# Rotary tables moved behind the value products, and waits, weight splits, copies and row peaks reordered in the stick-breaking, state-space, forgetting and latent layers

## The diff under test

In the cross-attention stage the rotary steps move: on VectorE from before the vx0 copy to between the next two splits and the vx1 copy, on ScalarE to behind the vx1 copy; the last four xa transposes come after the first two tiles of vx0 instead of after the second and fourth. In the stick-breaking layer the transposes of the gain and bias columns come ahead of the second V product, whose copies are waited for only ahead of its first use, a table load moves up, and one split moves behind an output copy. In the state-space layer one VectorE helper moves ahead of another. In the forgetting layer (fox) ScalarE's first query copy comes ahead of the gate work. In the latent layer (mla) the first up-projection waits tile by tile, and copies, peaks and parts of splits change places.

```diff
@@ pe_stick
-    for unit in ("q0", "q1", "k0", "k1", "v0", "v1"):
+    for unit in ("q0", "q1", "k0", "k1", "v0"):
...
         pe_stick_weights(k, j)
+        if j == 1:
+            k.nc.tensor.wait_ge(*k.out_act.by("v1"))
+            k.nc.tensor.wait_ge(*k.out_dve.by("v1"))
         pe_stick_output(k, j - 1)
@@ act_stick (dve_stick: the same move of its split)
-    k.nc.scalar.preload_act_table_set("natural_log_exp_and_others")
...
-        if j in (1, 2, 5, 6):
+        if j in (1, 5, 6):
             act_split(k, 1)
         act_stick_weights(k, j)
         act_stick_output(k, j - 1)
+        if j == 2:
+            act_split(k, 1)
@@ dve_ssd
+        if g < 3 and s == 2:
+            dve_ssd_late(k, g + 1)
         if g and s == 2:
             dve_z_norm(k, g - 1)
-        if g < 3 and s == 2:
-            dve_ssd_late(k, g + 1)
@@ act_fox
+    act_fox_turn(k, 0)
     act_fox_gate(k)
-    act_fox_turn(k, 0)
@@ dve_fox
+    dve_fox_turn_prob(k, 7)
     dve_split_part(k, 0, 3)
-    dve_fox_turn_prob(k, 7)
@@ mla_products
     for g in range(3):
-        pe.wait_ge(*k.lo_made.by("lat", 2))
...
         for kk in range(2):
+            if g == 0:
+                pe.wait_ge(*k.lo_made.by("lat", 1))
...
             pe.wait_ge(*k.out_act.by("mla1"))
+            pe.wait_ge(*k.lo_made.by("lat", 2))
@@ act_mla
+    act_lat_turn_pair(k, 0)
     act_lat_hi(k, 0)
-    act_lat_turn_pair(k, 0)
...
     act_lat_exp(k, 0)
+    act_fox_turn_prob(k, 0, LatPair)
     act_up_queries(k, 0)
-    act_fox_turn_prob(k, 0, LatPair)
@@ dve_mla
+    dve_lat_peaks(k, 0)
     dve_split_part(k, 0, 3)
-    dve_lat_peaks(k, 0)
     dve_fox_normalize(k, 0, LatPair)
+    dve_fox_turn_prob(k, 0, LatPair)
     dve_up_queries(k, 0)
-    dve_fox_turn_prob(k, 0, LatPair)
...
-    dve_split_part(k, 2, 3)
     dve_up_keys(k, 1)
     dve_fox_normalize(k, 2, LatPair)
+    dve_split_part(k, 2, 3)
...
+    dve_lat_peaks(k, 3)
     dve_fox_out(k, 2, LatPair)
-    dve_split_part(k, 1, 3)
-    dve_lat_peaks(k, 3)
...
@@ tensor_program
-    for unit in ("v0", "v1"):
-        pe_bank(k, unit)
-        pe_natural(k, unit, k.X)
+    pe_bank(k, "v0")
+    pe_natural(k, "v0", k.X)
     pe.wait_ge(*k.rows_in.by("mla_kva_norm_2", 4))
     pe_columns(k, "rest", column_tiles(k), k.psum_c)
+    pe_bank(k, "v1")
+    pe_natural(k, "v1", k.X)
...
             take(tiles, 1)
-            if half == 0 and j in (1, 3):
-                pe_turn(k, "xa", range(3 + j, 5 + j))
+            if half == 0 and j < 2:
+                pe_turn(k, "xa", range(4 + 2 * j, 6 + 2 * j))
@@ scalar_program
         act_split(k)
+        if c:
+            act.preload_act_table_set("natural_log_exp_and_others")
         act_copy_out(k, f"v{c}", k.v_n[:, 0:1, 512 * c:512 * c + 512])
...
     act_turn(k, "xa", k.X, col["g_pre_xa"])
-    act_rotary(k)
     act_split(k)
     act_copy_out(k, "vx0", k.vx[:, 0:1, 0:512])
     act_split(k)
     act_copy_out(k, "vx1", k.vx[:, 0:1, 512:1024])
+    act_rotary(k)
     act_split(k)
@@ vector_program
-    for c in range(2):
-        dve_split(k)
-        dve_copy_out(k, f"v{c}", k.v_n[:, 1:2, 512 * c:512 * c + 512])
+    dve_split(k)
+    dve_copy_out(k, "v0", k.v_n[:, 1:2, 0:512])
     dve_columns(k, "rest", column_tiles(k), k.psum_c)
...
+    dve_split(k)
+    dve_copy_out(k, "v1", k.v_n[:, 1:2, 512:1024])
     dve_stick(k)
...
     dve_turn(k, "xa", k.X, col["g_pre_xa"])
-    dve_rotary(k)
     dve_split(k)
     dve_copy_out(k, "vx0", k.vx[:, 1:2, 0:512])
     dve_split(k)
+    dve_rotary(k)
     dve_copy_out(k, "vx1", k.vx[:, 1:2, 512:1024])
```

More of the change, by code:

```diff
@@ L1230, in dve_stick @@
         dve_stick_output(k, j - 1)
+        if j == 2:
+            dve_split(k, 1)
     dve_stick_weights(k, STICK - 1)
@@ L3605, in dve_mla @@
     dve_lat_turn_pair(k, 4)
+    dve_split_part(k, 1, 3)
+    dve_fox_out(k, 3, LatPair)
     dve_split_part(k, 2, 3)
-    dve_fox_out(k, 3, LatPair)
-    dve_split_part(k, 0, 3)
     dve_lat_peaks(k, 4)
     dve_fox_normalize(k, 4, LatPair)
-    dve_split_part(k, 1, 3)
+    dve_split_part(k, 0, 3)
     dve_fox_turn_prob(k, 4, LatPair)
     dve_lat_turn_pair(k, 5)
+    dve_split_part(k, 1, 3)
+    dve_fox_out(k, 4, LatPair)
     dve_split_part(k, 2, 3)
-    dve_fox_out(k, 4, LatPair)
-    dve_split_part(k, 0, 3)
     dve_lat_peaks(k, 5)
@@ L3633, in dve_mla @@
     dve_fox_normalize(k, 7, LatPair)
+    dve_fox_turn_prob(k, 7, LatPair)
     dve_split_part(k, 2, 3)
-    dve_fox_turn_prob(k, 7, LatPair)
     dve_fox_out(k, 7, LatPair)
```

## The computation

```python
def first_block(x, mem, ...):
    h = rms_norm(x, g_pre_mix)
    q, k, v, z, xbc, dt_raw, ga, gs = _split(h @ w_in, IN_SIZES)
    o_att = stick_breaking_attention(q, k, v)          # 16 heads of 64
    o_ssm = ssd_branch(z, xbc, dt_raw, ...)            # Mamba-2, 4 groups
    merged = sigmoid(ga) * (o_att @ w_br_att) + sigmoid(gs) * (o_ssm @ w_br_ssm)
    x = x + rms_norm(merged @ w_mix_out, g_post_mix)
    h = rms_norm(x, g_pre_xa)
    mem_n = rms_norm(mem, g_mem)
    k, v = _split(mem_n @ w_xkv, (1024, 1024))         # K tiles, then V tiles
    q = h @ w_xq
    x = x + rms_norm(softmax(q @ k.T / 16) @ v @ w_xo, g_post_xa)   # 4 heads of 256
    h = rms_norm(x, g_pre_ffn)
    return x + rms_norm(swiglu(h, w_gu, w_down), g_post_ffn)

def second_block(x, mem, positions, ...):
    mem_kv = rmsnorm(mem, mem_norm) @ w_mem_kv
    ang = positions[..., None] * inv_freq              # 16 frequencies
    cos, sin = jnp.cos(ang), jnp.sin(ang)
    for i, mixer in enumerate((fox_mixer, mla_mixer)): # the second takes cos and sin
        p = rmsnorm(x, norm_mix[i]) @ w_mix_in[i]
        o = concatenate([mixer(p[..., :-256], ...), memory_cross(p[..., -256:], ...)])
        x = x + o @ w_out[i]
        x = x + conv_ffn(rmsnorm(x, norm_ffn[i]), ...)
    return x
```

## Where the time went without the edit

| what | value |
|---|---|
| time, median of 3 runs | 1326.37 us (1326.33 to 1327.44) |
| the profiled execution's own time | 1327.2 us |
| span of the profile | 1325.6 us |
| TensorE matmul (PE) busy | 1293.8 us, 98% |
| VectorE (DVE) busy | 978.1 us, 74% |
| ScalarE (ACT) busy | 692.8 us, 52% |
| GpSimd (POOL) busy | 175.6 us, 13% |
| mean DMA rate | 160 GB/s |

### Profiler output for the unedited kernel

One profiled execution on the slowest core, in us unless ns is written; L12 is line 12 of the kernel. 1 busy time (PEld: TensorE's weight loads), 2 busy tenths in 40 slices (PEclk: granted clock), 3 DMA queues, 4 the chain that ended last, 5 costly groups with the idle time before them and its releaser, 6 DMA issues.

```text
span 1325.6 us, 20001 instructions
## 1 busy us (share of the span) xinstructions
PE 1293.8 (98%) x7918; PEld 1125.0 (85%) x7918; DVE 978.1 (74%) x1545; ACT 692.8 (52%) x1016; POOL 175.6 (13%) x242
## 2 busy tenths in 40 slices
PE   8999999999999899999999999999999989999999
PEld 8988999778998798888888878888888867888887
DVE  6456588878646737766666877798888887798888
ACT  5345456544525526743334755655554775555553
POOL 8000030022000000110001231010000160000000
PEclk9999999999999999999999999999999999999999
DMA  9531454522644346466665633266665522366662
GB/s 316 180 119 66 161 180 171 191 64 96 240 158 156 141 150 191 127 192 190 190 199 168 207 126 114 76 197 191 191 190 178 180 70 80 108 195 190 191 200 86
DMA packets 208796, 212.59 MB, mean 160 GB/s; under 512 B 7489, under 2 KB 155923, under 8 KB 208704
## 3 DMA queue, kind: packets, MB, share of 16 engines
q1 hardware_dynamic: 205632, 206.25, 49.5%
q0 software_dynamic: 2480, 4.02, 0.9%
q10 hardware_dynamic: 592, 1.05, 0.2%
HBM read 210.25 MB, written 1.05 MB: 159 GB/s over the span
## 4 chain that ended last, share of the span: by engine, by line
PE 68%; DVE 6%; ACT 3%; issue 1%; DMA 1%; POOL 0%; SPq 0%; DVEq 0%; ACTq 0%
PE psum_b L2200 9%; PE psum_a L2200 9%; PE psum_b L2203 5%; PE psum_a L2203 5%; PE psum_c L529 4%; PE psum_c L530 4%; PE psum_c L531 4%; PE psum_a L529 3%; PE psum_a L531 3%; PE psum_a L530 3%; PE psum_b L529 3%; PE psum_b L531 3%; PE psum_b L530 3%; DVE w_lo L478 1%; PE psum_c L2719 1%
## 5 line engine op out<-in xcount | busy, mean ns | idle before, releaser
L468 ACT ACTIVATE w_hi<-raw 128x2048 fp32r<-128x2048 f32 (+3 forms) x231 | 368.2, 1630 | 24.3 <-PE psum_b L531 12.9
L478 DVE TENSOR_TENSOR w_lo<-raw,w_hi 128x2048 fp32r<-128x2048 f32 (+3 forms) x154 | 342.1, 2238 | 44.7 <-ACT w_hi L468 42.0
L2200 PE MATMUL psum_b<-x,w_hi 128*128 128x512 f32 x528 | 165.6, 395 | 0.0
L2200 PE MATMUL psum_a<-x,w_hi 128*128 128x512 f32 x522 | 164.1, 396 | 0.0
L491 DVE TENSOR_TENSOR w_lo<-raw,w_hi 128x512 fp32r<-128x512 f32 (+1 forms) x159 | 116.3, 734 | 4.1 <-ACT w_hi L468 4.1
L2203 PEld LDWEIGHTS psum_b<-x,w_lo 128*128 128x128 f32 x528 | 99.2, 188 | 23.2
L2203 PEld LDWEIGHTS psum_a<-x,w_lo 128*128 128x128 f32 x522 | 98.1, 188 | 22.8
L2282 POOL CAST ffn_hidden_hi<-ffn_h 128x256 fp32r<-128x256 f32 x66 | 51.2, 775 | 485.1 <-DVE ffn_h L2269 330.2
L2238 ACT ACTIVATE ffn_pre<-ffn_both,cols 128x256 f32<-128x256 f32 x88 | 50.3, 602 | 113.0 <-DVE ffn_both L2250 113.0
L529 PE MATMUL psum_c<-w_hi,ffn_hidden_hi 128*128 128x512 f32 x264 | 103.5, 392 | 0.6 <-DVE ffn_hidden_lo L2274 0.5
L2203 PE MATMUL psum_b<-x,w_lo 128*128 128x256 f32 x528 | 103.7, 278 | 0.0
(11 more groups left out here) (552 smaller groups left out, 3034.1 us busy)
## 6 DMA issues: line engine op xcount, KB each, us to landing
raw<-in_ffn_w_up_dram SPq DMA_DIRECT2D x88, 512.0 KB, 5.1
raw<-in_w_in_dram SPq DMA_DIRECT2D x39, 1024.0 KB, 5.8
raw<-in_w_gu_dram SPq DMA_DIRECT2D x44, 512.0 KB, 5.1
raw<-in_ffn_w_down_dram SPq DMA_DIRECT2D x44, 512.0 KB, 3.5
raw<-in_w_down_dram SPq DMA_DIRECT2D x22, 512.0 KB, 3.3
raw<-in_w_br_ssm_dram SPq DMA_DIRECT2D x8, 1024.0 KB, 5.2
raw<-in_w_xkv_dram SPq DMA_DIRECT2D x8, 1024.0 KB, 5.8
raw<-in_w_out_dram SPq DMA_DIRECT2D x8, 1024.0 KB, 5.0
```

The source lines that it names most:

```text
L468: act.activation(k.w_hi[:, s, 0:size], k.raw[:, s, 0:size], ACT.Copy).then_inc(*k.rounded.at(*key))
L478: dve.tensor_tensor(k.w_lo[:, s, 0:size], k.raw[:, s, 0:size], k.w_hi[:, s, 0:size].bitcast(F32), ALU.subtract).then_inc(*k.split.at(*key))
L2200: pe.matmul(ps[:, 512 * j:512 * j + 512].rearrange("p (n t) -> p n t", n=2), hi[j], k.X_both[:, :, kt, :], start=kt == 0, stop=False, skip ...
```

## Forecast, written ahead of the run

TensorE, busy 98% of the span, was taken to bound the kernel. 8.5 us from the pause and slow clock plus 2.7 us from smaller moves made 11.2 us: 1315.2 us predicted, between 1312.0 and 1319.0 us; faster 0.94.

## On the chip

Faster: a run takes 1.1% less time than it did.

The changed kernel took 1312.16 us (median of 4 runs, 1311.14 to 1312.86) against 1326.35 us; the ratio is 0.9889, 95% interval 0.9878 to 0.9901. That is 14.2 us by the medians and 14.7 us by the ratio (13.1 to 16.2).

The account below looks back on a forecast made before the run.

Parts of the forecast that it names:

- The pause and the slow clock: Cross-attention stage: TensorE's idle 5.6 us go and the clock stays at 2.4 GHz, giving back 2.9 us; 8.5 us together.
- The 32 us: Whole kernel: TensorE's own idle time and slow clock, all that can be won, some 32 us.
- The earlier transposes: Cross-attention stage: last xa transposes some 2.7 us earlier, helping the second V piece be split before TensorE needs it.
- The strongest way to the other side: Moved rotary steps stall TensorE 5.6 us, slow clock returns, latent layer loses 3 us: about 1329.5 us; slower 0.03.
- The smaller moves: Waits for gain columns, first fox query copy and latent turned probabilities shrink or go: 0.9 + 1.3 + 0.5 = 2.7 us.
- the first fox copy: Fox layer: most of TensorE's 1.7 us wait for the first query copy should go, taken at 1.3 us.
- The gain columns: TensorE's 0.9 us wait for these columns should be covered by the second V product, counted at 0.9 us.
- The latent layer: The 1.1 us wait for the turned probabilities shrinks, but up-projection work comes later; counted at 0.5 us.

## Afterwards

### Why the prediction was right on the main mechanism and too low on the smaller moves

The main cause of the 14.2 us is the place of the rotary steps. Before, VectorE did 25 small dependent steps in 5.4 us, which nothing needed until a much later layer, and ScalarE waited 4.6 us for the last of them before it rounded the weights of the second half of the V product; TensorE stood still for 5.6 us and then ran 5.9 us at a granted clock of 0.51, the level of 1.2 GHz. With these steps moved behind the splits, and nothing else changed, the kernel took 1318.97 us against 1327.03 us (ratio 0.9941, 0.9926 to 0.9956). In the trace of the whole change this stage makes up 8.6 us of the 14.4 us.

Point by point:

- **The pause and the slow clock, 8.5 us: right.** The trace of the changed kernel gains 8.6 us between the K products and the query product of this stage, the wait is gone and the clock is 1.00. That 2.9 us of it belong to the clock was argued from the stretch at 0.51. The kernel before with the pause filled by 22 matmuls that nobody reads took 1323.98 us against 1327.03 us (0.9984, 0.9975 to 0.9994); in its trace the clock stays at 1.00 and the stage is 2.6 us shorter, so the clock is a cost of its own. The Trainium skill (TensorE: Matmul & The Clock Gate, section "What's actually happening") says that the engine is throttled by default, and activity releases it. The traces agree, 0.51 behind the pause and 1.00 where it was filled. The 32 us that the prediction took as all that idle time and slow clock could give are the span less TensorE's busy time, so idle time alone; matmuls at the slow clock count as busy.
- **The earlier transposes, put at 2.7 us: right in size, but not needed.** Moved earlier with nothing else changed, they shortened the pause from 5.6 to 3.0 us and the kernel to 1324.17 us against 1327.03 us (0.9976, 0.9966 to 0.9985), with a slow stretch still behind it (0.71 over 5.9 us). The rotary move alone leaves no pause for them to shorten.
- **The strongest way to the other side: it did not come.** It was that the rotary steps would stall TensorE at their new place. They end at 462.5 us and hold VectorE's copy of the second V bank until then, 1.4 us after ScalarE began its own copy of that bank at 461.15 us, but TensorE was in the first query product then, with its weights already split, and waited for nothing.
- **The smaller moves, summed to 2.7 us: this step failed.** The changed kernel with its cross-attention part put back, which leaves these moves alone, was 7.0 us faster than before (ratio 0.9947, 0.9932 to 0.9961); in the trace of the whole change their stages add to 5.3 us. The sum was built from three waits and left out three moves, each of which took away a wait that the trace of before shows: ScalarE's split ahead of the third stick-breaking weights (1.0 us), the state-space norm ahead of the helper that frees a bank (0.8 us), and a part of a split ahead of the last turned probabilities of fox (0.7 us). These three moves alone gave 2.4 us (ratio 0.9982, 0.9972 to 0.9991). Of the priced terms, the first fox copy had been discounted from 1.7 to 1.3 us; the whole wait went, and that stage of the trace gained 1.9 us. The gain columns, put at 0.9 us, brought 0.6 us: the 704th matmul, behind them, starts 1.1 us earlier than before (103.04 against 104.16 us), of which 0.5 us were there from the first 10 us on. So the forecast of 11.2 us became 14.2 us by the medians (1312.16 us), and by the ratio the time is 1311.6 us (0.9889 of 1326.35 us), just under the low end of 1312.0.
- **The latent layer, put at 0.5 us: about right in size by luck, wrong in the way.** TensorE does get the turned probabilities sooner, which shortens that wait by 0.4 us, from 1.1 to 0.7; but most of the 1.9 us that it is ahead, 1.2 us, comes from waits that the prediction did not name, those for the attention weights ahead of their transposes. Over the layer these fell from 2.7 to 0.7 us; the moves in question, row peaks ahead of parts of splits, were not tried by themselves. Then TensorE waits 2.4 us, by the times for rotated keys of GpSimd, whose start in the layer did not move, and in the profiled execution runs the next 4.3 us at a clock of 0.60, which gives back 3.4 us. Later in the layer 1.6 us come back. With the latent layer alone changed the kernel took 1326.58 us against 1327.09 us (0.9993, 0.9984 to 1.0003).

What stays open: some 0.5 us of the difference between the two traces arise in the first 10 us, which the change does not touch, and in which six kernels with nothing changed there were 0.2 to 0.6 us early too. And the 7.0 us of the smaller moves hold 0.6 us of that start and 1.2 us from a shorter slow stretch behind the unchanged pause; in the full change that pause is gone, so it cannot count there. That an earlier copy of the queries on ScalarE would take away the new wait in the latent layer was not tried.

### What to carry to other kernels

Work that nothing needs soon (tables, constants) should stand behind the splits and copies that feed the bound engine, at a place where that engine has several us of work in hand. When a reordered kernel is to be priced, go through the bound engine's whole list of waits and ask of each small one whether a move touches what ends it: here three unpriced waits of 0.7 to 1.0 us, worth 2.4 us together, made most of the error. Where one chain becomes faster, look at the other engine that joins it next; if its start does not move, the gain turns into a wait there.

### What the runs showed of the hardware that was not expected

The length of the slow stretch behind the same pause differs: after a pause of 5.6 us at the same place the next 5.9 us ran at a mean granted clock of 0.51 in the trace of before, and of 0.72, a mix of the levels of 1.2 and 2.4 GHz, in the kernel with the cross stage put back, which is worth 1.2 us. And the pause of 2.4 us in the latent layer was followed by the lower level too: the mean clock behind it was 0.60 over 4.3 us in the trace of the changed kernel and 0.66 over 5.0 us with the latent layer changed alone. A third place shows that it is not the wait alone that decides. Behind the wait for the first fox query copy the clock was 1.00 in the trace of before, where the wait was 1.7 us; with only the transposes moved the wait was 1.8 us, and the next 3.5 us ran at 0.51, which cost 1.6 us. In that execution the short wait cost about twice its own length. With the latent layer changed alone, one of ten runs took 1322.70 us at a mean clock of 0.999, and the others 1325.48 to 1327.56 us at 0.995 or 0.996. What decides whether the clock falls after a short wait stays open.
